# One product fewer a head in a two-way chunked scan: the forward decay weights move to GpSimd, VectorE adds the two directions

## The chip, the cores and the metric

One core of one Trainium2 chip runs the whole program. The metric is device time in microseconds (us); lower is better. Five engines work side by side, each with its own in-order queue: TensorE (PE, with its weight loads PEld), VectorE (DVE), ScalarE (ACT), GpSimd (POOL) and SyncE (SP), which only issues transfers. They tell one another of finished work by semaphores.

## The reference, cut to what matters

The program is two transformer-like blocks over 512 tokens (plus 256 context tokens). The change is in the first block's state-space scan, which runs in both directions over the sequence:

```python
cb = jnp.einsum('bclgn,bcsgn->bgcls', cc, bc)
scores = cb[:, :, None] * jnp.exp(segsum(ac))
y_diag = jnp.einsum('bgrcls,bcsgrp->bclgrp', scores, xc)
y_off = jnp.einsum('bclgn,bcgrpn,bgrcl->bclgrp', cc, states[:, :-1], jnp.exp(cs))
...
y = yf + jnp.flip(yb, axis=1)
```

There are 4 groups of 8 heads, and 4 chunks of 128 tokens. Within a chunk a head's output in one direction is a 128x128 matrix of weights (decay times C.B, masked to one triangle) times the chunk's 64 input columns, plus a part that comes from the state that enters the chunk. Both directions multiply the same inputs `xc` (the step sizes are folded into the decays), and their results are added.

## The kernel before

**How the work is laid out.** `steps()` writes the whole program as one list of steps; `merge` interleaves several such lists by the costs in `SHARE`, and `AHEAD_OF` then moves single steps by hand. Every engine's program walks the same list and does its own part of each step, so the list sets the order on every engine.

**The scan.** For a group g, `ssd_states(g)` makes the states (steps "xt", "bt", "xw", "state"), and `ssd_chunks(g)` the outputs, chunk by chunk. For a chunk c and a direction d (0 forward, 1 backward) the steps are:

- "load" (SP): a DMA brings the running sums of the decays, spread over all partitions, into a slice of the tile `ec` (two chunks deep, two directions, an `inner` and an `outer` half of [128, 8 heads, 128] each). It waits until TensorE has finished the chunk two before.
- "cap" (VectorE, L2349): a minimum over `inner`. "decay" (ScalarE, L1632): eight exponentials of 128x128.
- "cbm" (VectorE, L2343): C.B from PSUM times a triangular mask, one each direction, into the small tile `cbm`.
- "cscale" (VectorE, L2355): `outer` times C, one each direction.
- "scale" (VectorE, L2361): `inner` times `cbm` over eight heads, 128x1024 float32, one each direction. This makes the weights.
- "out" (TensorE, L1273): for each pair of heads four products (forward weights, backward weights, forward state, backward state) accumulate in one PSUM bank. The two heads of a pair write to the two halves of the partitions. In float32 every product is two instructions, so a chunk has 64.
- "keep" (VectorE, L2369): the result out of PSUM.

**What runs between.** Beside group g's chunks TensorE does the projection of the next group's inputs ("xbc", L943, L944, L952: high and low parts of inputs and weights); beside group 3's it does the keys and values ("k", "tm", L1007, L1008, L1014). Their results leave PSUM by ScalarE (L1503) and VectorE ("taps", L2034 and L2037; "conv", L2314). A gemm takes the banks that the gemm two before it used, so it waits for that one's taps.

**Weights.** ScalarE casts each block of raw weights to its high part (`whi`, L1475), and GpSimd makes the low part (`wlo`) in two instructions of 128x512 (L2843 and L2844, both in `split_low`), which is called ahead of each step in GpSimd's loop. Its other work in this stretch is half of the state decays (L2906).

Of the kernel before, what the change touches and what calls it, by code (L numbers as in the profile page):

```python
# [7 lines left out]
ALU = mybir.AluOpType  # L8
# [6 lines left out]
P = 128  # L15
# [137 lines left out]
def ssd_chunks(g):  # L153

    def weights(c):
        return [(share("cap", g), [("cap", g, c, 0), ("decay", g, c, 0), ("cap", g, c, 1), ("decay", g, c, 1)]),
                (SHARE["cbm"], [("cbm", g, c), ("cscale", g, c, 0), ("cscale", g, c, 1)]),
                (SHARE["scale"], [("scale", g, c, 0), ("scale", g, c, 1)])]

    t = weights(0)  # L160
    t[0][1].insert(0, ("cb", g))
    for c in range(4):
        t.append((share("out", g), [("out", g, c), ("load", 4 * g + c + 2)]))
        if c < 3:
            t += weights(c + 1)
        t.append((SHARE["keep"], [("keep", g, c)]))
    return t
# [423 lines left out]
def program(nc, A, out, plan, before):  # L591

    ctx = ExitStack()
    with ctx:
# [5 lines left out]
        def at(*event):  # L600
            return before.points[event] if before else []
# [4 lines left out]
        def take(engine, ring, use):  # L606
# [5 lines left out]
        PE, ACTE, DVE, POOL, SP = (Engine(e, sems, n) for e, n in (  # L612
            (nc.tensor, "PE"), (nc.scalar, "ACT"), (nc.vector, "DVE"), (nc.gpsimd, "POOL"), (nc.sync, "SP")))
# [3 lines left out]
        gemm_done, mod_done, sums_done, turned = (signal(n, PE) for n in ("gemm_done", "mod_done", "sums_done", "turned"))  # L617
# [4 lines left out]
        v_wlow, v_xlow, v_moved, v_made, v_step = (signal(n, DVE) for n in ("v_wlow", "v_xlow", "v_moved", "v_made", "v_step"))  # L622
        p_wlow, p_xlow, p_made, p_step = (signal(n, POOL) for n in ("p_wlow", "p_xlow", "p_made", "p_step"))
# [75 lines left out]
        xtok = sbuf("xtok", [P, 6, 512], 136)  # L699
        Btok = sbuf("Btok", [P, 6, 128], 148)  # L700
        dtT = sbuf("dtT", [P, LT], 151)
        st = sbuf("st", [P, 2, 4, 512], 151)
# [168 lines left out]
        cbm = sbuf("cbm", [P, 2, 128], 216)  # L871

        inner = lambda g, c, d: ec[:, 2 * (c % 2) + d, 0, :, :]
        outer = lambda g, c, d: ec[:, 2 * (c % 2) + d, 1, :, :]
# [41 lines left out]
        def tensor_program():  # L916
            e = PE.e
# [99 lines left out]
            for s in plan.order:  # L1017
                k = s[0]
                if k == "init":
                    PE.wait_ge(at("constants"))  # L1020
                elif k == "total" and s[1] == "in":
                    b = bank(("stat", s[1]), (5,))
                    PE.wait_ge(at("squares", s[1]))
                    for t in range(6):
                        last = e.matmul(ps[:, b, t:t + 1], acc1[:, t * 128:(t + 1) * 128], ones[:, 0:1], start=True, stop=True)
                    last.then_inc(*sums_done.mark(("sum", s[1])))
                elif k == "total":
# [5 lines left out]
                    for i, (name, x) in enumerate(zip(parts_of(n), accs)):  # L1033
# [4 lines left out]
                        for t in range(nb):  # L1038
                            o, c = i * nb + t, slice(t * 128, (t + 1) * 128)
                            last = e.matmul(ps[:, b, o:o + 1], x[:, c], ones[:, 0:1], start=True, stop=(y is None))  # L1040
                            if y is not None:
                                last = e.matmul(ps[:, b, o:o + 1], y[:, c], ones[:, 0:1], start=False, stop=True)
                    last.then_inc(*sums_done.mark(("sum", n), *[("free", "sq4", (name, 7)) for name in parts_of(n) if n == "x1"]))
                elif k == "duo":
# [8 lines left out]
                    for x in two:  # L1053
                        p = plan.first[x]
                        i, b = plan.pair[p] % PAIRS, bank_of((x, 0))
                        c = slice(q * 128, (q + 1) * 128)
                        e.matmul(ps[:, b, :], whi[:, i, c], hi(q), start=(q == 0), stop=False)
                        e.matmul(ps[:, b, :], whi[:, i, c], lo(q), start=False, stop=False)
                    for x in two:
                        p = plan.first[x]  # L1060
                        i, b = plan.pair[p] % PAIRS, bank_of((x, 0))
                        if q == 2:
                            PE.wait_ge(at("split", p))
                        for r in {0: (), 1: (), 2: (0, 1, 2)}.get(q, (q,)):
                            c = slice(r * 128, (r + 1) * 128)
                            last = e.matmul(ps[:, b, :], wlo[:, i, c], hi(r), start=False, stop=(r == 7))
# [4 lines left out]
                elif k == "xturn":  # L1071
                    _, half, c = s
                    b = bank(s, ring_of_gemms[0])
                    for j in range(4):
                        PE.wait_ge(at("x3", 4 * half + j))
                        last = e.transpose(ps[:, b, j * 128:(j + 1) * 128], X[:, 4 * half + j, c * 128:(c + 1) * 128], ident)
                    last.then_inc(*turned.mark(("x turned by rows", half, c), *[("x read",)] * (half == 1 and c == 3)))
                elif k in ("o2", "o2t"):

                    hi, lo = PAIR["mp2"]  # L1080
                    if k == "o2":
# [12 lines left out]
                        for b, t, w in todo:  # L1094
                            last = e.matmul(ps[:, b, :], hi(q)[:, t], wl[:, w], start=False, stop=(q == 7))
# [7 lines left out]
                    for c, h, q in todo:  # L1103
# [4 lines left out]
                        w, t = slice(h * 512, h * 512 + 512), slice(c * 128, c * 128 + 128)  # L1108
# [3 lines left out]
                        last = e.matmul(ps[:, b, :], lo(q)[:, t], wh[:, w], start=False, stop=(q == 7))  # L1112
                        if q == 7:
                            last.then_inc(*gemm_done.mark(("o2", c, h)))
                elif k == "mv":

                    _, n, half = s
# [3 lines left out]
                    i = plan.pair[p] % PAIRS  # L1121
                    PE.wait_ge(at("high", p))
                    for c in (0, 1):
                        use = ("tm", "w_mv", n, c)
                        o = ps[:, bank(use, ring_of_gemms[0]) if half == 0 else bank_of(use), 0:256]
                        t = slice(c * 128, (c + 1) * 128)
                        for q in range(4):
                            k, w = 4 * half + q, slice(q * 256, (q + 1) * 256)
# [3 lines left out]
                    for c in (0, 1):  # L1132
                        use = ("tm", "w_mv", n, c)
                        o = ps[:, bank_of(use), 0:256]
                        t = slice(c * 128, (c + 1) * 128)
                        for q in range(4):
                            k, w = 4 * half + q, slice(q * 256, (q + 1) * 256)
                            last = e.matmul(o, hi(k)[:, t], wlo[:, i, w], start=False, stop=(k == 7))
# [4 lines left out]
                elif k == "modsum":  # L1143
# [3 lines left out]
                    for q in range(4):  # L1147
                        last = e.matmul(ps[32 * q:32 * q + 32, b, 0:128], ones[:, 0:32], weighed[:, j % 2, q * 128:q * 128 + 128],
                                        start=True, stop=True, tile_position=(0, 32 * q))
# [110 lines left out]
                elif k == "out":  # L1260
                    _, g, c = s
                    b = bank(s, (5,))
                    for d in (0, 1):
                        PE.wait_ge(at("weighted", g, c, d) + at("x turned out", g, c))
                        PE.wait_ge(at("C scaled", g, c, d))
                        PE.wait_ge(at("entering", g, d, c))
                    products = [(lambda h, d=d: xtok[:, c, h], inner(g, c, d)) for d in (0, 1)]
                    products += [(lambda h, d=d: st[:, d, c, h], outer(g, c, d)) for d in (0, 1)]
                    for r in range(0, 8, 2):
                        for i, (x, w) in enumerate(products):  # L1270
                            for half in (0, 1):
                                o = ps[half * 64:half * 64 + 64, b, (r // 2) * 128:(r // 2 + 1) * 128]
                                last = e.matmul(o, x(slice((r + half) * 64, (r + half) * 64 + 64)), w[:, r + half, :], start=(i == 0), stop=(i == 3))  # L1273
                    last.then_inc(*ssd_done.mark(("y", g, c), *[("group read", g)] * (c == 3)))
                elif k == "tm":
                    token_major(s)
# [674 lines left out]
        def vector_program():  # L1951
# [217 lines left out]
            for t, s in enumerate(plan.order):  # L2169
# [165 lines left out]
                elif k == "cbm":  # L2335
                    _, g, c = s
                    DVE.wait_ge(at("cb", g))
                    if c or g:
                        DVE.wait_ge(at("weighted", g, c - 1, 1) if c else at("weighted", g - 1, 3, 1))
                    else:  # L2340
                        DVE.wait_ge(at("step weights"))
                    for d, name in ((0, "trif"), (1, "trib")):
# [8 lines left out]
                elif k == "cscale":  # L2351
# [2 lines left out]
                    DVE.wait_ge(at("sums", g, c, d))  # L2354
                    e.tensor_tensor(outer(g, c, d), outer(g, c, d), CTs[g % 2][:, c * 128:(c + 1) * 128].unsqueeze(1).to_broadcast([P, 8, 128]),  # L2355
                                    ALU.mult).then_inc(*v_made.mark(("C scaled", g, c, d), *[("group read", g)] * (c == 3)))
                elif k == "scale":
                    _, g, c, d = s
                    DVE.wait_ge(at("decays", g, c, d))
                    DVE.wait_ge(at("masked", g, c))  # L2360
                    e.tensor_tensor(inner(g, c, d), inner(g, c, d), cbm[:, d, :].unsqueeze(1).to_broadcast([P, 8, 128]), ALU.mult).then_inc(  # L2361
                        *v_step.mark(("weighted", g, c, d)))
                elif k == "keep":
                    _, g, c = s
                    if g:
# [461 lines left out]
        def pool_program():  # L2827
# [21 lines left out]
            def after_last():  # L2849

                POOL.wait_ge(POOL.here())
# [17 lines left out]
            for t, s in enumerate(plan.order):  # L2869
# [25 lines left out]
                elif k == "state" and s[3] and s[2] == 1:  # L2895
# [8 lines left out]
                    if g and i < 4:  # L2904
                        POOL.wait_ge(at("out of", ("state", g - 1) + STATES[i + 6]))
                    e.tensor_tensor(heads(stt_[:, i % 2, :]), heads(last), head_scale(etot[:, c, h0:h0 + 8]), ALU.mult).then_inc(  # L2906
                        *p_made.mark(("decayed", g, d, n)))
                elif k == "kst" and s[1]:
                    kv = s[1]
                    r = slice(kv % 2 * 64, kv % 2 * 64 + 64)  # L2910
# [397 lines left out]
```

## Time and profile before

| | |
|---|---|
| median of 3 runs | 1986.69 us (1985.87 to 1987.69) |
| span of the profiled execution | 1984.3 us |
| what lies around the span, against the median | 2.4 us |
| busy share of the span | PE 98%, PEld 80%, DVE 54%, ACT 45%, POOL 44% |
| mean granted clock | 0.996 of full speed |
| chunk stages of groups 0, 1, 2 and 3 | 125 to 180, 216 to 286, 315 to 379 and 417 to 466 us |

The profiled execution has no time of its own outside the span in these records, so the table sets its span against the median. A row of the profile names a line of the kernel, an engine, what is written and read, and a time; "[1.33 <-ACT xsl L1503]" behind a row of the timeline means that the engine sat idle for 1.33 us ahead of it until that instruction of ScalarE released it. An instruction's duration also holds the time in which it waits for something other than a semaphore. Neighbouring instructions of an engine overlap by some 0.08 us in the records.

### The profile page before, as it was taken

What the parts mean: (1) busy time and instruction counts of PE and PEld (TensorE: products, weight loads), DVE (VectorE), ACT (ScalarE), POOL (GpSimd) and SP (SyncE); (2) the same over time, 40 slices, a digit from 0 to 9 for tenths busy, and PEclk for the clock granted to TensorE, in tenths of its full rate; (3) what the DMA queues carried; (4) which work ended last, traced back from release to release, by engine and by line L of the source; (5) the groups of instructions that cost most, each with busy time, mean ns of one, the idle gap of its engine ahead of it and who ended that gap; (6) DMA issues with size and microseconds to landing.
All of it is one profiled execution on the core that took longest, in us unless ns stands there. A gap on an engine that the chain in (4) does not pass through costs nothing.

```text
span 1984.3 us, 28065 instructions
## 1 busy us (share of the span) xinstructions
PE 1939.3 (98%) x11059; PEld 1590.2 (80%) x11059; DVE 1080.7 (54%) x1802; ACT 898.4 (45%) x1713; POOL 876.9 (44%) x672
## 2 busy tenths in 40 slices
PE   5999999999999999999999999999999999999998
PEld 4868887888788877888888888888788778888886
DVE  5577879694466646664544440345765576511114
ACT  3555656564455544233434342344555454422223
POOL 1323333234533326564444444454474461655542
PEclk9999999999999999999999999999999999999999
DMA  8255353543322117664332334336123223433331
GB/s 308 73 167 181 114 185 118 181 137 108 98 70 57 43 45 289 226 225 159 96 105 87 106 89 142 99 116 187 51 76 84 78 61 104 159 98 95 89 109 72
DMA packets 92323, 242.43 MB, mean 122 GB/s; under 512 B 28192, under 2 KB 31392, under 8 KB 90784
## 3 DMA queue, kind: packets, MB, share of 16 engines
q1 hardware_dynamic: 88784, 231.98, 37.2%
q10 hardware_dynamic: 3408, 8.65, 1.1%
q8 instruction: 88, 1.44, 0.3%
q14 instruction: 43, 0.35, 0.1%
HBM read 223.14 MB, written 14.29 MB: 120 GB/s over the span
## 4 chain that ended last, share of the span: by engine, by line
PE 92%; DVE 2%; ACT 2%; SPq 1%; DMA 1%; POOL 1%; issue 1%; ACTq 0%; DVEq 0%
PE ps L943 23%; PE ps L944 23%; PE ps L952 22%; PE ps L1273 3%; PE ps L1348 2%; PE ps L1335 2%; PE ps L1410 1%; PE ps L1323 1%; PE ps L1250 1%; PE ps L1007 1%; PE ps L1014 1%; PE ps L1008 1%; DMA modwb<-in_w_mod 1%; PE ps L947 1%; PE ps L1233 1%; PE ps L1429 1%
## 5 line engine op out<-in xcount | busy, mean ns | idle before, releaser
L2843 POOL TENSOR_TENSOR wlo<-raww,whi 128x512 fp32r<-128x512 f32 x207 | 281.1, 1358 | 687.1 <-ACT whi L1475 686.6
L1475 ACT CAST whi<-raww 128x1024 fp32r<-128x1024 f32 (+2 forms) x279 | 279.4, 1006 | 173.5 <-PE ps L952 146.9
L2844 POOL TENSOR_TENSOR wlo<-raww,whi 128x512 fp32r<-128x512 f32 x207 | 286.4, 1384 | 0.0
L943 PE MATMUL ps<-hT_h,whi 128*128 128x512 f32 (+1 forms) x688 | 252.7, 377 | 1.2 <-ACT whi L1475 0.6
L944 PE MATMUL ps<-hT_l,whi 128*128 128x512 f32 (+1 forms) x688 | 245.5, 366 | 0.0
L943 PE MATMUL ps<-H_h,whi 128*128 128x512 f32 x480 | 189.5, 395 | 0.6 <-DVE sq L2075 0.4
L944 PE MATMUL ps<-H_l,whi 128*128 128x512 f32 x480 | 187.1, 390 | 0.0
L952 PE MATMUL ps<-hT_h,wlo 128*128 128x512 f32 (+1 forms) x688 | 152.0, 363 | 0.0
L943 PEld LDWEIGHTS ps<-hT_h,whi 128*128 128x128 f32 x688 | 130.5, 190 | 25.9 <-issue 3.4
L944 PEld LDWEIGHTS ps<-hT_l,whi 128*128 128x128 f32 x688 | 130.5, 190 | 22.3 <-issue 1.9
L952 PEld LDWEIGHTS ps<-hT_h,wlo 128*128 128x128 f32 x688 | 119.3, 189 | 20.3
L2075 DVE SCALAR_TENSOR_TENSOR gt<-gt,ps 128x512 f32<-128x512 f32 x40 | 27.5, 687 | 197.6 <-PE ps L952 174.6
L943 PE MATMUL ps<-h_h,whi 128*128 128x512 f32 x336 | 130.7, 389 | 0.0
L944 PE MATMUL ps<-h_l,whi 128*128 128x512 f32 x336 | 130.7, 389 | 0.0
L952 PE MATMUL ps<-H_h,wlo 128*128 128x512 f32 x480 | 118.6, 389 | 0.0
L943 PEld LDWEIGHTS ps<-H_h,whi 128*128 128x128 f32 x480 | 90.2, 188 | 21.2 <-issue 1.4
L952 PEld LDWEIGHTS ps<-H_h,wlo 128*128 128x128 f32 x480 | 90.1, 188 | 18.7
L944 PEld LDWEIGHTS ps<-H_l,whi 128*128 128x128 f32 x480 | 90.2, 188 | 18.4 <-issue 0.2
L2847 POOL TENSOR_TENSOR wlo<-raww,whi 128x768 fp32r<-128x768 f32 (+2 forms) x37 | 65.1, 1758 | 82.5 <-ACT whi L1475 81.8
L2034 DVE SCALAR_TENSOR_TENSOR ua<-ps,vc,ua 128x511 f32<-128x511 f32 x44 | 33.0, 750 | 107.2 <-ACT ua L1503 107.2
L1632 ACT ACTIVATE ec<-ec,la 128x128 f32<-128x128 f32 x256 | 77.2, 389 | 29.5 <-DVE ec L2349 29.5
L952 PE MATMUL ps<-h_h,wlo 128*128 128x512 f32 x336 | 83.0, 389 | 0.0
(590 smaller groups left out, 4421.0 us busy)
## 6 DMA issues: line engine op xcount, KB each, us to landing
ec<-csd SPq DMA_DIRECT2D x32, 1024.0 KB, 8.0
raww<-in_w_up SPq DMA_DIRECT2D x44, 512.0 KB, 3.6
modr<-in_w_mod SPq DMA_DIRECT2D x32, 512.0 KB, 5.9
raww<-in_w_xbc SPq DMA_DIRECT2D x24, 512.0 KB, 3.8
raww<-in_w_gl SPq DMA_DIRECT2D x24, 512.0 KB, 3.6
raww<-in_w_z SPq DMA_DIRECT2D x16, 512.0 KB, 3.8
raww<-in_w_g SPq DMA_DIRECT2D x16, 512.0 KB, 3.6
raww<-in_w_os SPq DMA_DIRECT2D x16, 512.0 KB, 3.9
```

The lines of the kernel that those rows point to most:

```text
L943: e.matmul(o, whi[:, i, c], hi(k)[:, t0:t1], start=(k == 0), stop=False)
L944: e.matmul(o, whi[:, i, c], lo(k)[:, t0:t1], start=False, stop=False)
L952: last = e.matmul(o, wlo[:, i, c], hi(k)[:, t0:t1], start=False, stop=(k == kt - 1))
L1273: last = e.matmul(o, x(slice((r + half) * 64, (r + half) * 64 + 64)), w[:, r + half, :], start=(i == 0), stop=(i == 3))
L1335: last = e.transpose(ps[:, b, j * 128:(j + 1) * 128], Pm[:, (i % 2) * 4 + j, 1 + kb * 128:1 + (kb + 1) * 128], ident)
L1348: last = e.matmul(ps[par * 64:par * 64 + 64, b, 0:256].rearrange("p (a b) -> p a b", b=128), vt[:, c, kv * 64:(kv + 1) * 64], PT[:, kb, pa ...
L1475: e.copy(o, x.rearrange("p (k c) -> p k c", c=64) if p == plan.first["dt", 0] else x).then_inc(*w_high.mark(("high", p)))
L1632: last = e.activation(E[:, r, :], E[:, r, :], ACT.Exp, bias=la[:, c, h:h + 1])
L2034: e.scalar_tensor_tensor(out=dst[:, 1:T], in0=psum[:, 0:T - 1], scalar=V(names[0], m), in1=dst[:, 1:T], op0=ALU.mult, op1=ALU.add).then_in ...
L2843: e.tensor_tensor(o[:, 0:512], x[:, 0:512], h[:, 0:512].bitcast(F32), ALU.subtract).then_inc(*p_wlow.mark(("first half", p)))
L2844: e.tensor_tensor(o[:, 512:1024], x[:, 512:1024], h[:, 512:1024].bitcast(F32), ALU.subtract).then_inc(*p_wlow.mark(("split", p), ("raw fre ...
L2847: e.tensor_tensor(o, x, h.bitcast(F32), ALU.subtract).then_inc(*p_wlow.mark(("first half", p), ("split", p), ("raw free", p)))
```

## The change

In each chunk the forward "scale" moves from VectorE's queue to GpSimd's. VectorE does the backward one, then waits for GpSimd and adds the forward weights to the backward ones (new step "bothways"). TensorE multiplies the sum once, so a pair of heads has three products and not four; its wait for the weights stands behind those for C and the states, and the order of products puts the states first. The next chunk's "cbm" now waits for both weightings.

```diff
@@ def ssd_chunks
-                (SHARE["scale"], [("scale", g, c, 0), ("scale", g, c, 1)])]
+                (SHARE["scale"], [("scale", g, c, 0), ("scale", g, c, 1), ("bothways", g, c)])]
@@ TensorE, "out"
                     for d in (0, 1):
-                        PE.wait_ge(at("weighted", g, c, d) + at("x turned out", g, c))
                         PE.wait_ge(at("C scaled", g, c, d))
                         PE.wait_ge(at("entering", g, d, c))
-                    products = [(lambda h, d=d: xtok[:, c, h], inner(g, c, d)) for d in (0, 1)]
-                    products += [(lambda h, d=d: st[:, d, c, h], outer(g, c, d)) for d in (0, 1)]
+                    PE.wait_ge(at("weights of both", g, c) + at("x turned out", g, c))
+                    products = [(lambda h, d=d: st[:, d, c, h], outer(g, c, d)) for d in (0, 1)]
+                    products += [(lambda h: xtok[:, c, h], inner(g, c, 1))]
...
-                                last = e.matmul(o, x(slice(...)), w[:, r + half, :], start=(i == 0), stop=(i == 3))
+                                last = e.matmul(o, x(slice(...)), w[:, r + half, :], start=(i == 0), stop=(i == 2))
@@ VectorE, "cbm"
-                        DVE.wait_ge(at("weighted", g, c - 1, 1) if c else at("weighted", g - 1, 3, 1))
+                        for d in (0, 1):
+                            DVE.wait_ge(at("weighted", g, c - 1, d) if c else at("weighted", g - 1, 3, d))
@@ VectorE, weights
-                elif k == "scale":
+                elif k == "scale" and s[3]:
...
+                elif k == "bothways":
+                    _, g, c = s
+                    DVE.wait_ge(at("weighted", g, c, 0))
+                    after_last()
+                    e.tensor_tensor(inner(g, c, 1), inner(g, c, 0), inner(g, c, 1), ALU.add).then_inc(*v_step.mark(("weights of both", g, c)))
@@ GpSimd
+                elif k == "scale" and s[3] == 0:
+                    _, g, c, d = s
+                    POOL.wait_ge(at("decays", g, c, d))
+                    POOL.wait_ge(at("masked", g, c))
+                    e.tensor_tensor(inner(g, c, d), inner(g, c, d), cbm[:, d, :].unsqueeze(1).to_broadcast([P, 8, 128]), ALU.mult).then_inc(
+                        *p_made.mark(("weighted", g, c, d)))
```

## Rows read from the trace of the kernel before

**Rows 1.** The page, part 1: busy us of the engines, share, instructions.

```profile
PE 1939.3 (98%) x11059; PEld 1590.2 (80%) x11059; DVE 1080.7 (54%) x1802; ACT 898.4 (45%) x1713; POOL 876.9 (44%) x672
```

**Rows 2.** Windows over the four chunk stages: stretch, length, busy us (instructions), clock.

```profile
125.00:180.00 55.00, 55.00 (x475) 48.38 (x476) 54.37 (x78) 35.42 (x90) 19.08 (x10) 1.00 0.51 166
216.00:286.00 70.00, 70.00 (x558) 61.29 (x557) 61.04 (x88) 43.20 (x104) 19.79 (x15) 1.00 0.47 147
315.00:379.00 64.00, 64.00 (x534) 56.73 (x534) 57.03 (x88) 40.86 (x100) 15.66 (x12) 1.00 0.51 161
417.00:466.00 49.00, 48.23 (x493) 45.24 (x492) 35.03 (x47) 27.72 (x80) 15.76 (x10) 1.00 0.41 135
```

**Rows 3.** The chain in order of time (start, us): the "out" steps of chunks.

```profile
176.65 3.64 PE ps L1273 x64
281.95 3.65 PE ps L1273 x64
374.61 3.65 PE ps L1273 x64
424.82 3.71 PE ps L1273 x64
462.00 3.65 PE ps L1273 x64
```

**Rows 4.** GpSimd by source line: count, duration min/median/max in ns, shapes.

```profile
L2843 POOL TENSOR_TENSOR wlo<-raww,whi x207: 1268/1292/2305, 18.6 to 1937.1; 128x512 fp32r<-128x512 f32 x104
L2847 POOL TENSOR_TENSOR wlo<-raww,whi x37: 391/1837/2700, 1186.0 to 1921.8; 128x768 fp32r<-128x768 f32 x28, 128x512 fp32r<-128x512 f32 x8, 128x96 fp32r<-128x96 f32 x1
L2906 POOL TENSOR_TENSOR stt__97<-st,etot x16: 1042/1234/1497, 116.0 to 413.4; 128x512 f32<-128x512 f32 x16
```

**Rows 5.** Timeline where GpSimd's low parts meet VectorE: start, us, instruction.

```profile
133.40 0.74 DVE L2034 SCALAR_TENSOR_TENSOR xsl<-ps,vc,xsl 128x511 f32<-128x511 f32 x1
137.36 1.72 POOL L2843 TENSOR_TENSOR wlo<-raww,whi 128x512 fp32r<-128x512 f32 x1 [1.49 <-ACT whi L1475]
137.86 2.31 DVE L2349 TENSOR_TENSOR ec<-ec,csm 128x1024 f32<-128x1024 f32 x1
139.06 2.27 POOL L2844 TENSOR_TENSOR wlo<-raww,whi 128x512 fp32r<-128x512 f32 x1
183.37 1.78 DVE L2085 TENSOR_TENSOR xwc<-xtok,wdec 128x512 f32<-128x512 f32 x1
184.56 1.74 POOL L2844 TENSOR_TENSOR wlo<-raww,whi 128x512 fp32r<-128x512 f32 x1
```

**Rows 6.** Timeline of group 0: a low part, and the last chunk's backward scale.

```profile
132.67 1.97 POOL L2843 TENSOR_TENSOR wlo<-raww,whi 128x512 fp32r<-128x512 f32 x1 [7.78 <-ACT whi L1475]
172.95 2.32 DVE L2361 TENSOR_TENSOR ec<-ec,cbm 128x1024 f32<-128x1024 f32 x1
```

**Rows 7.** Timeline of group 1's first and last chunk.

```profile
225.61 2.35 DVE L2355 TENSOR_TENSOR ec<-ec,CTs 128x1024 f32<-128x1024 f32 x2
230.01 1.40 POOL L2843 TENSOR_TENSOR wlo<-raww,whi 128x512 fp32r<-128x512 f32 x1 [13.84 <-ACT whi L1475]
231.59 0.75 DVE L2034 SCALAR_TENSOR_TENSOR xsl<-ps,vc,xsl 128x511 f32<-128x511 f32 x1 [1.33 <-ACT xsl L1503]
249.38 1.51 DVE L2314 SCALAR_TENSOR_TENSOR xsc__88<-sq,xsc__88 128x256 f32<-128x256 f32 x1
270.62 2.37 DVE L2361 TENSOR_TENSOR ec<-ec,cbm 128x1024 f32<-128x1024 f32 x2
276.30 1.05 DVE L2314 SCALAR_TENSOR_TENSOR BTs<-sq,BTs 128x512 f32<-128x512 f32 x2
```

**Rows 8.** Timeline of group 2: the last chunk's two scales.

```profile
367.04 2.37 DVE L2361 TENSOR_TENSOR ec<-ec,cbm 128x1024 f32<-128x1024 f32 x2
```

**Rows 9.** What TensorE waited for, 100 to 480 us: total, times, longest.

```profile
PE ps L1273 <- DVE ec L2361: 0.8, 1, 0.8
```

**Rows 10.** A window in which the granted clock fell (column behind POOL's).

```profile
110.00:115.00 5.00, 4.58 (x17) 2.70 (x16) 1.77 (x3) 3.09 (x8) 1.21 (x1) 0.74 0.75 250
```

More of the change, by code:

```diff
@@ L1272, in tensor_program @@
                                 o = ps[half * 64:half * 64 + 64, b, (r // 2) * 128:(r // 2 + 1) * 128]
-                                last = e.matmul(o, x(slice((r + half) * 64, (r + half) * 64 + 64)), w[:, r + half, :], start=(i == 0), stop=(i == 3))
+                                last = e.matmul(o, x(slice((r + half) * 64, (r + half) * 64 + 64)), w[:, r + half, :], start=(i == 0), stop=(i == 2))
                     last.then_inc(*ssd_done.mark(("y", g, c), *[("group read", g)] * (c == 3)))
```

## The prediction, made before the change was run

> **What bounds the kernel now.** I read the page first. TensorE is busy for 98% of the span and the next engine for 54% [rows 1], so work taken from it is worth its full time wherever nothing else is close behind. Next the windows over the four chunk stages: TensorE has no idle time in the first three and 0.77 us in the fourth, but VectorE is busy for 54.4 of 55 us in group 0, 61.0 of 70 in group 1, 57.0 of 64 in group 2 and 35.0 of 49 in group 3 [rows 2]. The reader is to see that in the very stretch that changes a second engine is almost full. In the whole stretch TensorE waited for the weights once, for 0.8 us [rows 9]; everywhere else they were early. How early decides this case.
>
> **What TensorE loses.** An "out" step is 64 instructions in 3.65 us [rows 3], and 16 of them are 58.4 us. A quarter goes: 0.91 us a chunk, 14.6 us in all, leaving 2.74 us a step.
>
> **What VectorE loses and gains.** A forward scale (128x1024, two inputs in SBUF, 1.14 us from start to start: two in a row take 2.37 [rows 7]) is replaced by an add of the same shape with two inputs in SBUF. I take 1.14 for it too; that it waits for the scale just ahead of it may add a tenth, 2 us over 16 chunks at most. On paper VectorE's work stays as it was.
>
> **What GpSimd gets.** One 128x1024 product a chunk. No such row exists. Its 128x512 instructions take 1.04 at least with a broadcast input and 1.29 in the median for the low parts, a 128x768 one 1.84 [rows 4]. From below: twice 1.04 is 2.1 us. From above: 1.84 plus the step of 0.55 from 512 to 768 is 2.4 us. I take 2.2, as part of a recorded duration is entry and exit. GpSimd is busy for 19.1 us of group 0's 55 [rows 2], so it has room.
>
> **But the two engines hold one another up.** A cap on VectorE starts at 137.86 while GpSimd's low part of 137.36 runs to 139.08, and takes 2.31 us where it takes 1.22 alone: it ends 1.09 after GpSimd's end, as if it had begun there. The next low part starts at 139.06 and ends at 141.33, 1.16 after the cap's end. The pair at 183.37 and 184.56 shows the same by turns: a 128x512 product of VectorE, 0.68 us long where nothing meets it, takes 1.78, and the low part begun under it 1.74, one own length past VectorE's end [rows 5]. So each 128x512 of GpSimd in the way costs VectorE 1.1 to 1.15 us. A tap that reads PSUM and one SBUF tile ran in its usual 0.74 at 133.40, under the low part of 132.67 [rows 5, 6]. Caps, C scales, scales, the new add and the conv steps all read two SBUF tiles. I therefore price each forward scale at 2.2 us of VectorE's time if VectorE has such work at hand.
>
> The Trainium skill (SBUF — State Buffer, Who interferes with whom) says that a VectorE instruction with two SBUF inputs and a GpSimd instruction that reads SBUF exclude one another, and that the later one waits out the whole of the first. The trace agrees at 512 columns; no row here shows a GpSimd instruction of 1024, and by that rule it would hold VectorE for its full length, the sum below, where a sharing of bandwidth would cost it about half.
>
> **It has.** In group 1's first chunk the forward decays end at 226.65; VectorE is then in the first C scale (225.61 to 226.8). GpSimd's product takes 226.8 to 229.0, the second C scale ends at 230.15 and not 227.96. Now a second cost appears: ScalarE's cast comes just behind the backward decays, and the low part is due at 230.01 [rows 7]. Before, it fell behind the last scale, beside taps that it can't hold up. Now scale and add stand there and take turns with it: low part to 231.3, scale to 232.4, low part to 233.6, add to 234.7. The weights come at 234.7 instead of 230.25, 4.5 us later, half from the product and half from two low parts. TensorE wants them at 233.4.
>
> The same happens where a pair of low parts is due within about 1 us of the end of the backward decays: the first chunk of group 0, all four of group 1, all four of group 2 (one of them because VectorE is late by then), and two or three of group 3. Price 2 x 1.15 us each. Low parts that then no longer hit conv steps are given back: 4.3 us in group 1 (249.38 took 1.51 for 0.43 [rows 7], and three more such), 1.1 in group 2.
>
> **The walk, by group**, to the end of the last "out":
> - Group 0: VectorE has no gap from 125.6 on, and its last weights end at 172.95 + 2.32 = 175.27 [rows 6]. Add 4 x 2.2 and 2 x 1.15: 186.4. TensorE, which wants them at 173.8 with three shorter steps behind it, waits, and ends at 189.1 against 180.29 [rows 3]: **+8.8**.
> - Group 1: last weights end at 272.99 [rows 7]. Add 8.8, 8 x 1.15 = 9.2, less 4.3 and less the idle 1.33 at 231.59 [rows 7]: 285.4. TensorE ends at 288.1 against 285.60: +2.5. The turning of B waits for its conv, which ends 4.4 us after the weights (277.35 before, the row of 276.30 [rows 7]), so at 289.8: **+4.2**.
> - Group 2: last weights end at 369.41 [rows 8]. Add 8.8 and 9.2, less 1.1 and less 3.4 for three idle gaps of VectorE like the one at 231.59: 382.9. TensorE ends at 385.6 against 378.26 [rows 3]: **+7.3**.
> - Group 3: TensorE already starts on VectorE's word, with the first "out" at 424.82 [rows 3], the one wait of [rows 9]. 4.5 us later there, 0.9 back: +3.5. The next two chunks wait 1.7 and 2.0 beyond the shorter steps, 0.9 back each, the last none (it had 5.5 us of slack): **+4.1**.
>
> Sum +24.4 us: 14.6 saved, 39 waited. What follows each stage (states, z) has VectorE at 22 of 36 us or so and passes the delay on unchanged. SP's loads wait for "out" two chunks earlier and shift with it. Against the median of 1986.69 this gives **2011 us**; the span should read 2009. Each wait may also bring a fall of the granted clock: from 110 to 115 us, behind a wait, it was 0.74 in the mean, which is 2.6 us at the lower of its two levels (1.2 and not 2.4 GHz) and costs 1.3 us of work [rows 10]. I leave this out of the sum and in the range, up to four times.
>
> **Rivals.**
> 1. *The product holds VectorE, but the low parts slip by elsewhere.* Then only 2.2 a chunk: group 0 +6.5, groups 1 and 2 about -0.7 each (VectorE's ends at 280.5 and 374.8 just about meet the shortened TensorE), group 3 +1.9. Sum +7: 1994 us. For it: a few tenths in the casts' times decide. Against: they follow ScalarE's decays, which VectorE's delay shifts too.
> 2. *VectorE is not held up* by an in-place product with a small broadcast operand. Place: the C scales of each chunk. Then groups 1 and 2 give 3.65 each, group 3 about 2.7, group 0 only 2.3 because VectorE's 175.27 bounds it: -12, 1974.5 us, faster. It decides if the hold is under about 1.7 us a chunk. Against: the hold at each meeting with two SBUF inputs [rows 5].
> 3. *GpSimd's queue becomes the wait.* Low parts stand behind a product that waits for decays, and TensorE reaches them (L952) late. Up to 2.2 more for each of some nine pairs: +44, 2031. Against: TensorE never waited for GpSimd in this stretch [rows 9] and low parts are made two blocks ahead; ScalarE does the decays before the cast anyway.
> 4. *The halves cancel*, with a hold near 1.7 us: within 4 us of before.
>
> TensorE's count must fall by 256 whatever happens, so "it does nothing" is no case.
>
> **Chances.** Forecast 0.55, rival 1 0.27, rival 2 0.07, rival 3 0.06, rival 4 0.05. Within 0.2% (4 us) is about what a measurement of this kernel can tell from no change. So slower 0.88, same 0.05, faster 0.07. The range runs from rival 1's 1994, less 1, to the forecast with a product of 2.4 us (+3) and four falls of the clock (+5), 2019; rivals 2 to 4 and the tails stay out.
>
> **What would show it.** 48 instructions an "out" in 2.74 us. The second C scale of most chunks at 3.3 us and not 1.22, the product on GpSimd at 2.2 to 3.4; adds of 2.3 us in the chunks named. TensorE idle ahead of "out" by 35 to 40 us in all, most in groups 0 and 2, the releaser the add. VectorE's busy time up by 30 us or more with the same number of instructions. I am wrong if C scales keep 1.22 us, or if TensorE's waits name GpSimd's low parts.

## The result and the profile after

The changed kernel takes 2024.42 us, the median of 5 runs (2022.98 to 2027.34), beside 1987.22 us for the kernel before in 5 runs (1985.87 to 1987.8). The ratio is 1.0192, with an interval of 1.018 to 1.0203: slower by 37.2 us. The sign was forecast; the time lies 13 us above the forecast of 2011 and 5 above the end of its range. The profiled execution has a span of 2026.0 us against 1984.3, 41.7 us more; it is the longest of the five.

The page, part 1 (busy us, share of the span, instructions), answers to [rows 1]:

```profile
PE 1941.0 (96%) x10803; PEld 1590.0 (78%) x10803; DVE 1099.6 (54%) x1802; ACT 898.8 (44%) x1713; POOL 933.4 (46%) x688
```

TensorE has the 256 instructions less, but its busy time is no lower. The chain shows the "out" steps, start and length in us, which answer to [rows 3]:

```profile
189.70 2.77 PE ps L1273 x48
...
402.06 5.39 PE ps L1273 x48
...
486.14 2.84 PE ps L1273 x48
...
503.20 4.42 PE ps L1273 x48
```

At the full clock a step now takes 2.77 us, as forecast; two of these four took longer because they ran partly at half rate. The ends of the last "out" of each group lie at 192.47, 301.72, 407.45 and 507.62, where they were at 180.29, 285.60, 378.26 and 465.65. The delay grows in every group.

Windows over the four chunk stages (columns as in [rows 2], to which they answer; the clock follows POOL):

```profile
126.00:193.00 67.00, 57.76 (x419) 50.53 (x419) 59.66 (x77) 35.52 (x90) 28.72 (x15) 0.90 0.43 138
228.00:302.00 74.00, 68.03 (x491) 59.05 (x490) 63.96 (x83) 40.91 (x100) 34.02 (x17) 0.98 0.44 139
336.00:408.00 72.00, 62.85 (x468) 55.32 (x467) 66.25 (x85) 40.41 (x98) 36.62 (x16) 0.95 0.43 143
445.00:508.00 63.00, 50.45 (x434) 46.88 (x433) 35.65 (x49) 29.04 (x82) 23.38 (x14) 0.89 0.34 113
```

TensorE, which had no idle time in three of them, now has 9.2, 6.0, 9.2 and 12.6 us. VectorE isn't full either: 59.7 of 67 us in group 0 and 66.3 of 72 in group 2. Somebody else is late. What TensorE waited for from 100 to 520 us (total us, times, longest), where [rows 9] had 0.8 us in one wait, and below it what VectorE waited for from 120 to 520 us:

```profile
PE ps L1273 <- DVE ec L2368: 19.7, 5, 6.6
PE ps L1273 <- DVE yg L2375: 16.9, 6, 6.0
```

```profile
DVE ec L2368 <- POOL ec L2918: 26.5, 5, 7.6
DVE ec L2362 <- ACT ec L1632: 12.5, 11, 2.5
```

Read one behind the other: "out" (L1273) waits for the add (L2368) and for the drain of y (L2375, which stands behind the add on VectorE), 36.6 us in all; and the add waits for GpSimd's product (L2918), in five chunks, 26.5 us. The product takes 3.5 us at most, as its source line says (count, duration min/median/max in ns, stretch, shapes), so a wait of 7.6 isn't its length:

```profile
L2918 POOL TENSOR_TENSOR ec<-ec,cbm x16: 2332/3230/3509, 136.4 to 498.5; 128x1024 f32<-128x1024 f32 x16
```

The timeline of group 0's first chunk (start, length, engine, instruction; in brackets the idle time ahead and its releaser) tells what it is:

```profile
132.83 1.23 DVE L2362 TENSOR_TENSOR ec<-ec,cbm 128x1024 f32<-128x1024 f32 x1 [0.47 <-ACT ec L1632]
...
133.81 1.39 POOL L2849 TENSOR_TENSOR wlo<-raww,whi 128x512 fp32r<-128x512 f32 x1 [7.78 <-ACT whi L1475]
135.16 1.27 POOL L2850 TENSOR_TENSOR wlo<-raww,whi 128x512 fp32r<-128x512 f32 x1
136.38 2.34 POOL L2918 TENSOR_TENSOR ec<-ec,cbm 128x1024 f32<-128x1024 f32 x1
138.76 1.23 DVE L2368 TENSOR_TENSOR ec<-ec 128x1024 f32<-128x1024 f32 x1 [4.71 <-POOL ec L2918]
```

GpSimd stood idle for 7.78 us, with the forward decays ready before the backward ones that released VectorE at 132.83, because the low parts were ahead of the product in its queue and they waited for ScalarE's cast. That cast comes behind the backward decays in this chunk. So the product didn't start when its data came, but when the data of two other instructions had come and both were done, at 136.38; the add followed at 138.76. The same order stands in five chunks, written here as group/chunk: 0/0, 1/0, 3/0, 3/1 and 3/3. In 3/1 the forward decays ended at 463.33, and the product came 7.4 us later:

```profile
468.15 1.39 POOL L2849 TENSOR_TENSOR wlo<-raww,whi 128x512 fp32r<-128x512 f32 x1 [9.70 <-ACT whi L1475]
469.50 1.28 POOL L2850 TENSOR_TENSOR wlo<-raww,whi 128x512 fp32r<-128x512 f32 x1
470.75 2.40 POOL L2918 TENSOR_TENSOR ec<-ec,cbm 128x1024 f32<-128x1024 f32 x1
```

In the code this comes from `split_low(plan.upto[t])`, which GpSimd calls ahead of each of its steps: it makes every low part that the written order wants up to there. A block's step that raises this count stands between the "decay" and the "scale" of these chunks.

In the other chunks the product could start within about a microsecond of its data, and the two engines took turns, as forecast. Here is group 1's second chunk:

```profile
255.35 2.35 DVE L2356 TENSOR_TENSOR ec<-ec,CTs 128x1024 f32<-128x1024 f32 x2
256.47 3.51 POOL L2918 TENSOR_TENSOR ec<-ec,cbm 128x1024 f32<-128x1024 f32 x1 [5.89 <-ACT ec L1632]
258.77 2.29 DVE L2362 TENSOR_TENSOR ec<-ec,cbm 128x1024 f32<-128x1024 f32 x1 [1.06 <-ACT ec L1632]
259.94 2.27 POOL L2849 TENSOR_TENSOR wlo<-raww,whi 128x512 fp32r<-128x512 f32 x1
261.17 2.13 DVE L2368 TENSOR_TENSOR ec<-ec 128x1024 f32<-128x1024 f32 x1
262.18 2.25 POOL L2850 TENSOR_TENSOR wlo<-raww,whi 128x512 fp32r<-128x512 f32 x1
263.22 1.11 DVE L2375 SCALAR_TENSOR_TENSOR yg<-xsl,vc,ps 128x128 f32<-128x128 f32 x4
```

Each instruction ends about its own length after the end of the other engine's: the product holds the scale, the scale the low part, the low part the add. And "out", whose weights are there at 263.30, starts at 264.39 only: it uses one PSUM bank, and the "keep" that empties it now stands behind the add.

### The profile page after: what moved, and what is told of

It reads as the page before. It is cut to its first block, busy times and chain, and to the rows that moved or that the text cites. A ratio compares the mean times of both kernels' runs of the same rounds, so it can differ in the third digit from the quotient of the medians.

```text
span 2026.0 us, 27600 instructions
## 1 busy us (share of the span) xinstructions
PE 1941.0 (96%) x10803; PEld 1590.0 (78%) x10803; DVE 1099.6 (54%) x1802; ACT 898.8 (44%) x1713; POOL 933.4 (46%) x688
## 4 chain that ended last, share of the span: by engine, by line
PE 81%; DVE 9%; ACT 4%; issue 3%; POOL 2%; DMA 0%; ACTq 0%; SPq 0%; DVEq 0%; POOLq 0%
PE ps L943 20%; PE ps L944 20%; PE ps L952 19%; PE ps L1348 2%; PE ps L1335 1%; ACT ec L1632 1%; PE ps L1323 1%; PE ps L1273 1%; PE ps L1410 1%; DVE ec L2362 1%; DVE ec L2356 1%; DVE ec L2368 1%; PE ps L1250 1%; DVE ec L2350 1%; PE ps L947 1%
## 5 line engine op out<-in xcount | busy, mean ns | idle before, releaser
L2849 POOL TENSOR_TENSOR wlo<-raww,whi 128x512 fp32r<-128x512 f32 x207 | 287.0, 1387 | 617.7 <-ACT whi L1475 617.3
L2850 POOL TENSOR_TENSOR wlo<-raww,whi 128x512 fp32r<-128x512 f32 x207 | 289.0, 1396 | 0.0
L1273 PE MATMUL ps<-ec,st 128*64 128x128 f32 x512 | 49.8, 324 | 36.5 <-DVE ec L2368 19.7
```

The costliest lines, as they stand in the source:

```text
L2849: e.tensor_tensor(o[:, 0:512], x[:, 0:512], h[:, 0:512].bitcast(F32), ALU.subtract).then_inc(*p_wlow.mark(("first half", p)))
L2850: e.tensor_tensor(o[:, 512:1024], x[:, 512:1024], h[:, 512:1024].bitcast(F32), ALU.subtract).then_inc(*p_wlow.mark(("split", p), ("raw fre ...
```

## The experiments

The theory: the order in GpSimd's queue makes the excess over the forecast, and the hold of VectorE by GpSimd the forecast's part. Its rivals: the clock makes the excess; VectorE's load alone, with the new add, makes the loss. What speaks for the clock are seven spells from 126 to 508 us in which TensorE's granted clock was 0.51 to 0.54, its lower level of 1.2 GHz and not 2.4; here the first, the last two and the sum of all seven:

```profile
138.10:144.90 6.80, 4.77 (x48) 4.80 (x48) 6.07 (x9) 2.40 (x5) 1.66 (x2) 0.52 0.17 64
...
455.50:465.80 10.30, 5.95 (x52) 5.65 (x53) 6.17 (x7) 4.30 (x14) 2.95 (x2) 0.51 0.19 52
503.30:506.70 3.40, 3.40 (x36) 3.40 (x38) 0.00 (x0) 0.00 (x0) 1.16 (x1) 0.53 0.35 73
sum 41.00, PE 32.38 PEld 30.45 DVE 30.57 ACT 16.20 POOL 11.47; mean PE 4.63 PEld 4.35 DVE 4.37 ACT 2.31 POOL 1.64
```

It was busy for 32.38 us of them. At the full clock that work would have taken about half, some 16 us less; with the 36.6 us of waits that makes 53 us, beside the 41.7 us by which this execution is longer and the 14.6 that three products save, 56 in all. All runs up to e6_queue_keep have three products unless said otherwise, and each is compared with the kernel before as measured beside it.

### The clock kept up (e1_warm)

```
+ WARM = {(0, 0): 25, (0, 1): 5, (0, 2): 18, (1, 0): 22, ... (3, 3): 15}     # 193 small products
  ahead of "out":
+     n = WARM.get((g, c), 0)
+     if n:
+         PE.wait_ge(at("entering", g, 0, 3) + at("entering", g, 1, 0))
+         keep_warm(3, n)
```

> The change as it is, with small bfloat16 products (128x384, results unused, into an idle bank) on TensorE ahead of eleven "out" steps, as many as fill most of the wait that the trace of the changed kernel shows there (5 to 36 of some 0.17 us). They leave every wait in its place. Theory (the waits come to what was forecast, and the 13 us beyond the forecast are TensorE's work at half clock behind the waits): the granted clock stays at 1.00 from 130 to 500 us, the two-product steps after it take 2.8 us everywhere and the time falls by 10 to 13 us, to 2011 to 2014. Rival (the 13 us are longer waits than forecast, and the clock's falls hit only work that would wait anyway): 2022 to 2026, as the change.

Measured 2022.69 us against 1985.96, a ratio of 1.0184 [1.0167, 1.0201], where the change has 1.0192. The mean clock of the stretch did rise, from 0.95 in the changed kernel (first row) to 0.99 (second):

```profile
126.00:508.00 382.00, 340.24 (x2222) 282.66 (x2222) 295.20 (x387) 206.64 (x522) 173.61 (x97) 0.95 0.41 134
```

```profile
126.00:505.00 379.00, 361.41 (x2417) 291.21 (x2416) 299.51 (x388) 206.54 (x522) 172.56 (x96) 0.99 0.41 134
```

The time stayed: 36.7 us above the kernel before, where the change has 37.2, with intervals that overlap; 10 to 13 us less was the theory, and the rival's 2022 to 2026 was met. In chunk 0/0 the last dummy ends at 137.8, the add at 138.08, and "out" starts at 138.22: it begins when the add is done, however fast TensorE worked before. The theory of the clock falls. Work done at half rate had for the most part filled time in which TensorE would have waited anyway; a microsecond or two could hide in the intervals.

### The product ahead of the low parts (e2_queue)

```
  GpSimd's loop:
-     split_low(plan.upto[t])
+     if not held:
+         split_low(plan.upto[t])
+     if k == "decay" and s[3] == 0:
+         held.add(s[1:3])
+     if k == "scale" and s[3] == 0:
+         held.discard(s[1:3])
```

> The change as it is, but GpSimd issues no low part between a chunk's first decay step and its product, so the product stands ahead of them in its queue. Theory (in five chunks, 0/0, 1/0, 3/0, 3/1 and 3/3, the product stood behind low parts that wait for ScalarE's cast, and VectorE's add waited 26.5 us for it in all): VectorE's wait for GpSimd falls from 26.5 to under 5 us, TensorE's idle ahead of "out" by 8 to 12 us, and with fewer falls of the clock the time by 10 to 16, to 2008 to 2014. Rival (the shared hold on VectorE alone makes the delay, the queue's order only moves it): within 4 us of the change, 2020 to 2027.

Measured 2009.28 us, 1.0117 [1.0102, 1.0132], inside the expected 2008 to 2014: 23.3 above the kernel before, so the order in GpSimd's queue had cost 37.2 - 23.3 = 13.9 us. GpSimd in group 0's first chunk:

```profile
130.97 2.97 POOL L2924 TENSOR_TENSOR ec<-ec,cbm 128x1024 f32<-128x1024 f32 x1 [4.50 <-ACT ec L1632]
134.25 1.92 POOL L2849 TENSOR_TENSOR wlo<-raww,whi 128x512 fp32r<-128x512 f32 x1 [0.31 <-ACT whi L1475]
```

The product starts at 130.97 and not at 136.38. VectorE has no wait for the product left, and TensorE's two waits have shrunk from 36.6 to 25.6 us:

```profile
PE ps L1273 <- DVE yg L2375: 13.7, 4, 4.5
PE ps L1273 <- DVE ec L2368: 11.9, 5, 4.0
```

This kernel is the one that the forecast had priced (+24.4). VectorE's busy time is now 1116.1 us, 35.4 above the kernel before, which the forecast had put at 30 or more. What it still loses lies in the hold and in VectorE's load.

### No product on GpSimd (e3_vector)

```
- elif k == "scale" and s[3]:        # VectorE: both scales again, then the add
+ elif k == "scale":
- elif k == "scale" and s[3] == 0:   # GpSimd: dropped
...
```

> The change without GpSimd: VectorE does both scales and the add, TensorE makes three products. VectorE has 1.14 us a chunk more than in the kernel before and nothing more on GpSimd. Theory (the loss is GpSimd's: its hold on VectorE and its queue): no C scale over 2.4 us, group 0 ends some 2 us later than before, groups 1 to 3 gain 2.5 to 3.6 each, total 6 to 8 us faster than before, 1979 to 1982. Rival (VectorE has no room for the add and the longer chain to the weights costs as such): slower than before, 1990 to 2000.

Measured 1996.43 us, 1.0054 [1.0039, 1.0069]: 10.5 us slower than before, and not faster. The expectation missed; its rival, that VectorE has no room for the add, met its 1990 to 2000. Two things are mixed in it. One is the add's own length, and the other is that the add brings VectorE into the low parts' way. Both engines in group 0's first chunk, in one order of time:

```profile
130.85 2.35 DVE L2362 TENSOR_TENSOR ec<-ec,cbm 128x1024 f32<-128x1024 f32 x2
132.38 1.97 POOL L2849 TENSOR_TENSOR wlo<-raww,whi 128x512 fp32r<-128x512 f32 x1 [7.78 <-ACT whi L1475]
133.31 2.12 DVE L2368 TENSOR_TENSOR ec<-ec 128x1024 f32<-128x1024 f32 x1
134.31 2.25 POOL L2850 TENSOR_TENSOR wlo<-raww,whi 128x512 fp32r<-128x512 f32 x1
```

The source line of the add says how often (count, min/median/max in ns):

```profile
L2368 DVE TENSOR_TENSOR ec<-ec x16: 1224/2122/2136, 133.3 to 467.9; 128x1024 f32<-128x1024 f32 x16
```

The sixteen adds take 30.4 us, and VectorE's busy time rises by 30.1. With nothing in the way they would take 16 x 1.23 = 19.7 us; the other 10.7 are the meetings. By the ends of "out", as the walk below is read, the loss is 5.6 us in group 0, 0.7 in group 1, 4.1 in group 2 and 1.2 in group 3. In group 0, where VectorE had 0.6 us to spare in 55, the four adds' own 4.9 us would nearly explain it. How the 10.5 us divide between the two is not shown.

In the timeline above the add takes 2.12 us for 1.2, so the weights come at 135.43 and not with the scale's end at 133.20, 2.2 us later, while TensorE saves 0.91. Its waits, 18.2 us, are more than the 14.6 that three products save:

```profile
PE ps L1273 <- DVE ec L2368: 9.8, 5, 2.9
PE ps L1273 <- DVE yg L2375: 8.4, 4, 3.9
```

So of e2_queue's 23.3 us, 10.5 are there with the add on VectorE alone, and moving the product to GpSimd costs another 12.8 (2009.28 - 1996.43). VectorE is busy for 1116.1 us in e2_queue with 1802 instructions and for 1110.8 us here with 1818: sixteen less, and more time. Sixteen scales at 1.22 us are 19.5 us of VectorE's work; taken away, they leave 1091.3, so by this estimate the product on GpSimd lengthened VectorE's other instructions by some 24.8 us, 1.55 a chunk. The forecast had 2.2.

### Four products, the product on GpSimd, no add (e4_four, e5_four_queue)

```
- (SHARE["scale"], [("scale", g, c, 0), ("scale", g, c, 1), ("bothways", g, c)])
+ (SHARE["scale"], [("scale", g, c, 0), ("scale", g, c, 1)])
- products += [(lambda h: xtok[:, c, h], inner(g, c, 1))]
+ products += [(lambda h, d=d: xtok[:, c, h], inner(g, c, d)) for d in (0, 1)]
...
```

Both keep the changed kernel's order of products, the states first. e5_four_queue has the edit of e2_queue as well.

> GpSimd makes the forward weights, but there is no add and TensorE makes four products, as before. VectorE loses 1.14 us of work a chunk. Theory (hold 2.2 us a chunk plus the queue's delay in five chunks): still slower than before though VectorE has less to do, 2000 to 2015, with the product on GpSimd at 2.3 to 3.5 us. Rival (the add and its wait are what costs): within 4 us of before, 1983 to 1991.

> GpSimd makes the forward weights, four products, no add, and GpSimd's product stands ahead of the low parts in its queue. VectorE has 1.14 us a chunk less to do and is held for some 2.2. Theory (the queue's order costs about 14 us, the hold the rest): 4 to 8 us slower than before, 1990 to 1994. Rival (the queue's order costs only together with the add that waits for the product on VectorE): as with four products and the queue as changed, 2001 to 2005.

Measured 2003.33 us for the first, 1.0086 [1.0071, 1.0102], and 1995.55 for the second, 1.0046 [1.0033, 1.006]. The first is +17.4, inside the expected 2000 to 2015; the second is +9.6, between its theory (1990 to 1994) and its rival (2001 to 2005), as the order cost less than the 14 us that the theory took. Half of the change, the move to GpSimd that should have unloaded VectorE by 18 us, thus loses by itself, and the order of the queue costs 7.8 us here too. In the second TensorE waits for 8.0 us in these rows, in the first of them for a scale that is still in VectorE's hands:

```profile
PE ps L1273 <- DVE ec L2362: 5.5, 4, 1.8
PE ps L1273 <- DVE yg L2375: 2.5, 3, 1.1
```

### The "keep" ahead of the backward scale (e6_queue_keep)

```
+ (('keep', 1, 0), ('scale', 1, 1, 1)),     # and so for chunks 1 to 3 of groups 1 and 2
...
```

on top of e2_queue.

> The change with the product ahead of the low parts, and in groups 1 and 2 VectorE takes the last chunk's result out of PSUM before its backward scale and not behind the add. The "out" step uses one bank and waits for that. Theory (the result's 1.1 us stand between the add and the next "out" though VectorE is idle for 1.06 us ahead of the scale): 3 to 5 us faster than the same without it (2009.3), 2004 to 2006. Rival (VectorE's total of work decides, not its order): 2008 to 2011.

Measured 2007.3 us, 1.0105 [1.0092, 1.0119], between theory and rival. That is 2 us below e2_queue, and the two intervals overlap. TensorE's waits say what became of the 13.7 us that had the "keep" for releaser:

```profile
PE ps L1279 <- DVE ec L2374: 21.0, 8, 4.0
PE ps L1279 <- DVE yg L2381: 0.9, 1, 0.9
```

Most of them came back as waits for the add (L2374 here), 21.9 us in all where there were 25.6. The wait of "out" for its own bank is a small part of the loss at most; this test leaves it undecided whether it is any.

### Three products only where the weights come early (e7 to e10)

These start from the kernel before, with both scales on VectorE, and put the add and three products only into chosen chunks.

```
+ BOTH = [(1, 2), (1, 3), (2, 0), (2, 2), (3, 3)]                # e7; e9 has (3, 2) too, e10 also (2, 3)
+ ... [("scale", g, c, 0), ("scale", g, c, 1)] + [("bothways", g, c)] * ((g, c) in BOTH)
+ both = (g, c) in BOTH
+ products = [(...) for d in ((1,) if both else (0, 1))]
```

They also keep the kernel before's order of products and of TensorE's waits, where the changed kernel takes the states first; no run tests that difference by itself.

e8_pick_ten has all of group 1, the first three chunks of group 2 and the last three of group 3, with "keep" moved as above.

> The kernel before, but in five chunks (1/2, 1/3, 2/0, 2/2 and 3/3, counted as group/chunk) VectorE adds the two directions and TensorE makes three products; GpSimd has nothing of it. They are chunks whose weights were ready 4.7 to 10.1 us ahead of TensorE. Theory (an add costs nothing where the weights wait longer than what it and the low parts that it meets take): 5 x 0.91 = 4.6 us less, 1981 to 1983. Rival (VectorE's work is on the path as a total): no gain, 1985 to 1988.

> As the last, in ten chunks (all of group 1, the first three of group 2, the last three of group 3), with the results taken out of PSUM ahead of the backward scale in groups 1 and 2. Theory: 9.1 us saved, 2 to 4 waited in 1/1 and 2/1, whose weights had 2.4 and 3.9 us to spare: 1979 to 1982. Rival (the tight chunks give back more than all save): 1986 to 1992.

> The five chunks with an add on VectorE and three products, and 3/2 beside them (2.4 us to spare before, and VectorE in group 3 has the most idle time). Theory (an add is free while the weights stay ahead of TensorE): 0.9 us less than with five, 4 to 5.5 us less than before, 1980.5 to 1982. Rival: 3/2 gives it back, as five or worse, 1983 to 1985.

> As with six, and 2/3 too, whose weights had 5.1 us to spare but which comes after the adds of 2/0 and 2/2. Theory: another 0.9 us, 1979.5 to 1981.5. Rival (VectorE in group 2 is then late by more than it has to spare, as in the run with ten chunks, where TensorE waited 1.8 us there): as six or up to 2 us worse, 1981 to 1984.

| kernel | median us (runs) | before, beside it | ratio, interval |
|---|---|---|---|
| e7_pick_five | 1982.88 (11) | 1985.95 (21) | 0.9982 [0.9973, 0.9991] |
| e8_pick_ten | 1986.48 (11) | 1985.95 (21) | 1.0001 [0.9993, 1.001] |
| e9_pick_six | 1980.86 (9) | 1985.52 (19) | 0.9973 [0.9964, 0.9983] |
| e10_pick_seven | 1982.09 (11) | 1985.52 (19) | 0.9979 [0.997, 0.9988] |

The theories for five and six chunks were met. Those for ten and seven missed, and their rivals' ranges hold the times. Five chunks could give 5 x 0.91 = 4.6 us and gave 3.1; six could give 5.5 and gave 4.7. The wait for the weights in the six-chunk kernel is no longer than before [rows 9]:

```profile
PE ps L1277 <- DVE ec L2365: 0.8, 1, 0.8
```

With ten, where 9.1 us were to be had, nothing was left, and the waits say why:

```profile
PE ps L1283 <- DVE ec L2376: 3.7, 2, 2.6
PE ps L1283 <- DVE ec L2371: 2.6, 2, 1.8
PE ps L1283 <- DVE yg L2383: 1.8, 2, 1.0
```

The first row names the add, the second a scale and the third the "keep", 8.1 us together.

The seventh chunk adds nothing that can be measured; six and seven can't be told from each other. The six-chunk kernel beats the kernel before by 4.7 us and so the changed one by some 42 (37.2 + 4.7).

## Why the prediction was right in sign and wrong in size

- **What bounds the kernel, and what TensorE saves:** right. A step of 48 instructions takes 2.77 us, where 2.74 was forecast, and where the weights are early the saving does reach the end of the kernel (4.7 of 5.5 us in e9_pick_six). VectorE's closeness behind TensorE decided the part of the loss that was forecast.
- **The product's own length:** 2.2 forecast, 2.33 measured where nothing met it. That is near the upper bound of 2.4.
- **The hold:** right in mechanism, not in place or size. Two C scales take 2.35 us together in the first row of the timeline of chunk 1/1, and there the product, which came second, waited and took 3.51; where it came first, VectorE's next one took its own time on top of the product's rest (258.77 to 261.06, 1.08 after the product's end). The Trainium skill (SBUF — State Buffer, Who interferes with whom) says that the later of the two waits out the whole of the first; the trace now agrees at 1024 columns also. But the forecast wrote that the second C scale of *most* chunks would take 3.3 us. It was not so, and C scales that keep 1.22 us were one of its own two signs of being wrong:

```profile
L2356 DVE TENSOR_TENSOR ec<-ec,CTs x32: 1207/1220/3442, 130.0 to 489.8; 128x1024 f32<-128x1024 f32 x32
```

The median of these 32 rows is 1.22 us (1.215 in e2_queue), and the price was paid by the scale, the add and the product instead. VectorE's busy time rose by 18.9 us and not by 30 or more; in e2_queue, with the order as forecast, it rose by 35.4.
- **The low parts:** this is the step that failed and took the time out of the range. The forecast put GpSimd's product at 226.8 to 229.0 and the low part at 230.01 behind it, and said of the other order that "ScalarE does the decays before the cast anyway". It took the order of the data for that of the queue. ScalarE does come to the decays first, but GpSimd takes its instructions in the order in which they are written, and in five chunks the low parts are written ahead of the product. They wait for the cast, and the product, whose data has long been there, waits behind them. e2_queue prices this at 13.9 us.
- **The walk by group:** forecast +8.8, +4.2, +7.3 and +4.1. By the ends of "out" (and for group 1 the first "out" of group 2, 353.30 against 332.41), less 1.2 us by which this execution started later, the changed kernel shows +11.0, +8.7, +8.3 and +12.8. The excess is largest in group 3 (8.7) and then in group 1 (4.5) and group 0 (2.2), which hold the five chunks; group 2 holds none and is 1.0 off. In e2_queue's profile the same stages, less 1.6 us of later start, give +10.0, +4.3, +7.6 and +3.0. With the order of the queue as forecast, the walk was right to within 2 us in each group, and the sum to 1.1 (23.3 against 24.4). Part of that agreement is luck. The walk's terms for VectorE in groups 0 to 2 alone add up to 41.7 us (11.1, 13.7 and 16.9), and its busy time rose by 35.4 in all; and of TensorE's waits, 13.7 us named the "keep", which the walk didn't have. For group 3 the terms as written (+3.5, then 1.7 and 2.0 less 0.9 each, then 0.9 back) give +4.5 and not +4.1.
- **TensorE's idle time ahead of "out":** 35 to 40 us forecast, 36.6 measured. The number is met by chance: the loss held the 13.9 us of the queue's order, and some 16 us of it stood in work at half rate and not in idle time. In e2_queue, the case that was priced, the two waits make 25.6 us.
- **The clock:** falls were counted in the range at 1.3 us each. There were more than forecast (seven spells, 41.0 us at the lower level), and e1_warm shows that they cost nothing here that can be measured.
- **The rivals:** rival 3 named GpSimd's queue, but the other way round: low parts late behind the product, with TensorE waiting for them. That wait isn't in the trace. Rival 1, the hold alone, wasn't seen as a whole; e5_four_queue at +9.6 is another sum, with four products and no add. Rival 2, no hold, is excluded, and so is rival 4, a time within 4 us of before.

The range missed because no case in it had the product waiting in its own queue. The bounds were put around durations, and none around an order. That the 13.9 us are the order's is shown by one edit that leaves all work as it is. How much of e3_vector's 10.5 us comes from the add's own length and how much from its meetings with low parts is not shown; no run took the low parts away.

## What to carry to other kernels

When a step is moved to another in-order engine, write down which instructions stand ahead of it there and what *they* wait for, from the code that issues them and not from the times at which its data come. Here that was worth more than the moved instruction's length. To unload a nearly full VectorE by GpSimd was no relief here, where both read SBUF: 16 products moved made this kernel 12.8 us slower than the same kernel with them on VectorE. And a saving on the busiest engine that adds work to the next is best taken chunk by chunk, where the profile shows that the next engine is early: six chunks of sixteen gained 4.7 us, all sixteen lost 10.5 (there with the states' products first).

## What the runs showed of the hardware that was not expected

- Half rate behind waits cost nothing that could be measured. TensorE's clock was at 1.2 GHz for 41.0 us of the stretch, in spells of 3.4 to 10.3 us behind its waits; with most of the waits filled by dummy products and the mean clock at 0.99, the time went from 1.0192 to 1.0184 of before. In this stretch VectorE set the pace, and not TensorE.
- Where both engines had SBUF work at hand they took strict turns. In chunk 1/1 scale, low part, add and low part follow one another with each on record for about twice its own time (2.29, 2.27, 2.13 and 2.25 us for 1.2 to 1.3), though the next instruction of the same engine was ready. From this one would expect that each instruction added to either engine in such a stretch lets one more of the other's in ahead of the last; no run tests that by itself.
